# Combine on two row groups, bias in four 64x64 tiles, and down weights in 8 KB runs, in the mixture-of-experts part of one Trainium2 kernel

### Which function is being tuned?

```python
logits = hf @ router_w + router_b                 # 256 x 32
top_vals, top_idx = lax.top_k(logits, 4)
gates = jax.nn.softmax(top_vals, axis=-1)
# for each expert e, for the tokens routed to it:
gu = xblk @ w_gate_up[e] + b_gate_up[e]           # 1024 -> 2048
x_glu, x_lin = jnp.split(gu, 2, axis=-1)
x_glu = jnp.minimum(x_glu, 7.0)
x_lin = jnp.clip(x_lin, -7.0, 7.0)
act = x_glu * jax.nn.sigmoid(1.702 * x_glu) * (x_lin + 1.0)
yb = act @ w_down[e] + b_down[e]                  # 1024 -> 1024
# y[token] += gate * yb, and at the end
h = layer_norm(2 ** 0.25 * h + y)
```

### What does the change do?

Four things change together.

- `combine` uses the 64 rows that count: `GT` holds the transposed gates as they come, 128 rows, and the matmul for output half hf takes rows 64 hf to 64 hf + 63 of both `GT` and `ysb`. ScalarE makes one copy in place of two, and POOL's zero fills go away.
- The bias takes 64 of the 128 rows of `sel4` and `bgu`: blocks 0 and 1 lie in rows 0 to 63, blocks 2 and 3 in rows 64 to 127. The order is 0, 2, 1, 3. The wait for the selection stands ahead of the last gate/up piece, and no longer ahead of the bias.
- The rows of the down weights are dealt anew: in each half of 512 rows partition p gets rows 4p to 4p + 3, and a load brings two adjacent rows of it, 8 KB in one run. The runs of neighbouring partitions start 16 KB apart in memory.
- So that the activations meet the right weight rows, the transposes before the down matmuls take every fourth column of `xl` as their weights.

```diff
-        GTz = attnT_m[:, :].rearrange("p (a f t) -> p a f t", a=2, f=2)
+        GT = attnT_m[:, 0:512].rearrange("p (a t) -> p a t", a=2)
...
         def dn_src(e, j):
-            return w_dn[e, 2 * j * P:2 * (j + 1) * P, :].rearrange("(k p) n -> p k n", p=P)
+            half = w_dn[e, (j // 2) * 512:(j // 2) * 512 + 512, :].rearrange("(p r) n -> p r n", r=4)
+            return half[:, 2 * (j % 2):2 * (j % 2) + 2, :]
...
-                    sp.dma_start(dn_ring[:, 2 * j:2 * j + 2, :],
-                                 w_dn[bass.ds(e, 1), 2 * j * P:2 * (j + 1) * P, :].rearrange("o (k p) n -> p (o k) n", p=P)).then_inc(dn_loaded[j], 16)
+                    half = w_dn[bass.ds(e, 1), (j // 2) * 512:(j // 2) * 512 + 512, :].rearrange("o (p r) n -> (o p) r n", r=4)
+                    sp.dma_start(dn_ring[:, 2 * j:2 * j + 2, :], half[:, 2 * (j % 2):2 * (j % 2) + 2, :]).then_inc(dn_loaded[j], 16)
...
-                    act.activation(GTz[0:64, a, 0, :], psY[0:64, 0:256], ACT.Copy).then_inc(gt_ready, 1)
-                    act.activation(GTz[64:128, a, 1, :], psY[64:128, 0:256], ACT.Copy).then_inc(gt_ready, 1)
+                    act.activation(GT[:, a, :], psY[:, 0:256], ACT.Copy).then_inc(gt_ready, 1)
...
-            pool.memset(GTz[0:64, :, 1, :], 0.0).then_inc(gtz_zero, 1)
-            pool.wait_ge(gtz_zero, 1)
-            pool.memset(GTz[64:128, :, 0, :], 0.0).then_inc(gtz_zero, 1)
-            pool.wait_ge(gtz_zero, 2)
...
-                        pe.matmul(ps[2 * tt + hf][:, :], GTz[:, a, hf, tt * P:(tt + 1) * P], ysb, start=False, stop=False, skip_group_check=True).then_inc(combined, 1)
+                        rows_of_half = slice(64 * hf, 64 * hf + 64)
+                        pe.matmul(ps[2 * tt + hf][:, :], GT[rows_of_half, a, tt * P:(tt + 1) * P], ysb[rows_of_half, :],
+                                  start=False, stop=False, skip_group_check=True).then_inc(combined, 1)
...
                         pe.wait_ge(gu_loaded[a][k], it * 16 + 16)
+                        if i == KD - 1:
+                            pe.wait_ge(sel_ready, n + 1)
...
-                    pe.wait_ge(sel_ready, n + 1)
-                    for q in range(4):
+                    for q in (0, 2, 1, 3):
                         bank, hf = (psA, psB)[q // 2], q % 2
-                        ins = pe.matmul(bank[64 * hf:64 * hf + 64, :], sel4[a][:, q, :], bgu, start=False, stop=True, skip_group_check=True)
+                        rows_of_two = slice(64 * (q // 2), 64 * (q // 2) + 64)
+                        ins = pe.matmul(bank[64 * hf:64 * hf + 64, :], sel4[a][rows_of_two, q, :], bgu[rows_of_two, :],
+                                        start=False, stop=True, skip_group_check=True)
...
-                        ins = pe.transpose(psY[:, j * P:(j + 1) * P], xl[:, j * P:(j + 1) * P], ident)
+                        ins = pe.transpose(psY[:, j * P:(j + 1) * P], xl[:, j::4], ident)
```

More of the change, by code:

```diff
@@ L180, in trunk_and_moe @@
         slots_ready, count_ready, pad_ready = sem("slots_ready"), sem("count_ready"), sem("pad_ready")
-        gtz_zero = sem("gtz_zero")
         p_ready, gather_psum, xt_ready = sem("p_ready"), sem("gather_psum"), sem("xt_ready")
@@ L1202, in combine @@
                 pe.wait_ge(y_ready, n + 1)
-                pe.wait_ge(gt_ready, n * 2 + 2)
+                pe.wait_ge(gt_ready, n + 1)
                 for tt in range(TT):
                     for hf in range(2):
-                        pe.matmul(ps[2 * tt + hf][:, :], GTz[:, a, hf, tt * P:(tt + 1) * P], ysb, start=False, stop=False, skip_group_check=True).then_inc(combined, 1)
+                        rows_of_half = slice(64 * hf, 64 * hf + 64)
+                        pe.matmul(ps[2 * tt + hf][:, :], GT[rows_of_half, a, tt * P:(tt + 1) * P], ysb[rows_of_half, :],
+                                  start=False, stop=False, skip_group_check=True).then_inc(combined, 1)
             def pair_work(it, first=False):
@@ L1241, in pair_work @@
                     if a == 1:
-                        if first:
-                            pe.wait_ge(gtz_zero, 2)
                         combine(0, n - 1)
```

### What does the profiler show before the change?

One profiled execution on the slowest core, in us unless ns is written; L12 is line 12 of the kernel. 1 busy time (PEld: TensorE's weight loads), 2 busy tenths in 40 slices (PEclk: granted clock), 3 DMA queues, 4 the chain that ended last, 5 costly groups with the idle time before them and its releaser, 6 DMA issues.

```text
span 1207.1 us, 13899 instructions
## 1 busy us (share of the span) xinstructions
PE 1146.2 (95%) x5396; PEld 538.7 (45%) x5396; DVE 307.6 (25%) x586; ACT 157.3 (13%) x293; POOL 61.3 (5%) x82
## 2 busy tenths in 40 slices
PE   6999999899999999999999999999999999999996
PEld 5788885533333333333333333333333333333332
DVE  5899653511111111111111111111111111111114
ACT  4222400111010101010101010101010101010100
POOL 4000040300000000000000000000000000000000
PEclk9999999999999999999999999999999999999998
DMA  9643876499999999999999999999999996999990
GB/s 347 187 139 132 328 256 260 185 366 419 418 417 418 418 418 417 418 418 417 418 417 418 418 417 418 418 418 418 418 418 418 417 418 241 385 417 416 418 378 36
DMA packets 88855, 438.06 MB, mean 363 GB/s; under 512 B 8224, under 2 KB 9376, under 8 KB 56064
## 3 DMA queue, kind: packets, MB, share of 16 engines
q1 hardware_dynamic: 87840, 435.14, 89.4%
q0 software_dynamic: 704, 2.49, 0.7%
q10 hardware_dynamic: 288, 0.12, 0.0%
HBM read 436.67 MB, written 1.05 MB: 363 GB/s over the span
## 4 chain that ended last, share of the span: by engine, by line
PE 84%; DVE 12%; ACT 2%; issue 1%; DMA 0%; SPq 0%; DVEq 0%; POOL 0%
PE ps L1220 37%; PE ps L1259 19%; PE ps L1206 9%; PE ps L967 5%; PE ps L1229 5%; PE ps L1157 3%; PE ps L1111 2%; ACT mid L453 2%; PE ps L1252 1%; DVE mid L698 1%; PE ps L1059 1%; DVE wide L910 1%; DVE wide L913 1%; DVE wide L906 1%; DVE mid L688 1%
## 5 line engine op out<-in xcount | busy, mean ns | idle before, releaser
L1220 PE MATMUL ps<-gu_ring,hT_mem 128*64 128x512 f32 x2048 | 445.8, 593 | 0.0
L1220 PEld LDWEIGHTS ps<-gu_ring,hT_mem 128*64 128x64 f32 x2048 | 148.1, 137 | 292.2 <-issue 292.1
L1259 PE MATMUL ps<-dn_ring,mid 128*64 128x512 f32 x1024 | 226.8, 595 | 24.3 <-ACT mid L453 24.3
L906 DVE TENSOR_SCALAR wide<-ps 128x512 f32<-128x512 f32 x32 | 22.1, 691 | 515.2 <-PE ps L1229 515.2
L1259 PEld LDWEIGHTS ps<-dn_ring,mid 128*64 128x64 f32 x1024 | 73.0, 137 | 157.6 <-issue 155.7
L1206 PE MATMUL ps<-mid,attnT 128*128 128x512 f32 x256 | 115.2, 593 | 0.0
L445 ACT ACTIVATE wide<-wide 128x512 f32<-128x512 f32 x32 | 20.2, 630 | 643.9 <-DVE wide L906 643.9
L967 PE MATMUL ps<-hT_mem,gu_ring 128*128 128x256 f32 x448 | 99.6, 382 | 0.0
L915 DVE COPY mid<-ps 128x512 f32<-128x512 f32 x32 | 22.1, 691 | 289.4 <-PE ps L1259 289.4
L967 PEld LDWEIGHTS ps<-hT_mem,gu_ring 128*128 128x128 f32 x448 | 84.2, 190 | 14.2 <-issue 2.1
L1157 PEld LDWEIGHTS ps<-Pm,h 128*128 128x128 f32 x544 | 65.1, 196 | 13.5 <-issue 13.5
(11 more groups left out here) (197 smaller groups left out, 614.6 us busy)
## 6 DMA issues: line engine op xcount, KB each, us to landing
gu_ring<-in_w_gu_dram SPq DMA_DIRECT2D x256, 1024.0 KB, 14.1
dn_ring<-in_w_dn_dram SPq DMA_DIRECT2D x128, 1024.0 KB, 11.5
gu_ring<-in_w_in_dram SPq DMA_DIRECT2D x16, 1024.0 KB, 9.9
gu_ring<-in_w_o_dram SPq DMA_DIRECT2D x4, 1024.0 KB, 6.2
gu_ring<-in_w_glu_dram SPq DMA_DIRECT2D x2, 1024.0 KB, 5.9
gu_ring<-in_w_us_dram SPq DMA_DIRECT2D x2, 1024.0 KB, 5.9
gu_ring<-in_w_ua_dram SPq DMA_DIRECT2D x2, 1024.0 KB, 6.7
mid<-in_lnrows_dram POOLq DMA_DIRECT2D x3, 512.0 KB, 5.2
```

The costliest lines, as they stand in the source:

```text
L906: dve.tensor_scalar(xg, psA[:, :], LIMIT, None, ALU.min).then_inc(xg_ready, 1)
L1220: ins = pe.matmul(bank[64 * hf:64 * hf + 64, :], XT[:, k, CAP * a:CAP * a + CAP], gu_ring[:, a, k, q * 512:(q + 1) * 512], start=(i == 0), ...
L1259: ins = pe.matmul(psY[64 * hf:64 * hf + 64, :], actT[:, k % 4, CAP * (k // 4):CAP * (k // 4) + CAP], dn_ring[:, k, hf * 512:(hf + 1) * 512 ...
```

### How fast was the old version?

| | before |
|---|---|
| median of three runs | 1210.28 us |
| lowest, highest | 1208.54, 1211.18 us |
| span of the profiled execution | 1207.1 us |
| TensorE busy | 1146.2 us (95%) |
| VectorE, ScalarE, GpSimd busy | 307.6, 157.3, 61.3 us |
| read from memory | 436.67 MB, 363 GB/s over the span |
| gate/up matmuls, L1220 | 2048 records, 445.8 us |
| down matmuls, L1259 | 1024 records, 226.8 us |
| combine, L1206 | 256 records, 115.2 us |
| bias, L1229 | 256 records, 60.5 us |

### What happened to the run time?

Run time went down by 2.5%.

The changed kernel takes 1179.76 us (median of four runs, 1179.34 to 1181.63) where the kernel before takes 1210.73 in the same comparison. The ratio is 0.9751 with a 95% interval of 0.9737 to 0.9765, so the kernel is 31 us faster. The forecast was 1180 us.

A forecast was written before the change was run, and what follows sets the result against it. TensorE was taken as the bound, DMA 0.5% behind. Terms -0.66 (expert 0's bias), -6.7 (runs), -12.0 (lead), -10.5 (last pairs) and 0 (end) total -29.9: span 1207.1 to 1177.2, plus 3.2 gives 1180 us; range 1170 to 1193.

The forecast's parts named there:

- runs, up to expert 25: Down-weight loads in 8 KB runs: 0.27 us less per expert, -6.7 us over experts 1 to 25.
- lead used up, and expert 0's shorter bias: Expert 25's down matmuls end 2.2 us after the last landing, -12.0 us; expert 0's loads released earlier, -0.66 us.
- three last pairs: Experts 26 to 31: TensorE sets the pace again, 3 x 3.51 = -10.5 us.
- Which engine binds where: DMA's stream binds until the swap at expert 25 (59.8 us a pair), TensorE in experts 26 to 31 (56.5).
- Row groups: Combine and bias on 64-row tiles side by side: combine -1.71 us, bias -0.86 us, each shape change +0.2 us.
- side remark: TensorE's pair: without the cost of tile shape changes, 0.8 us per pair better and the end 2 us earlier.
- The stride: Transposes before the down matmuls, weights read in 16-byte steps: taken as 0, bounds 0 and 1.7 us per expert.
- slower rival: Strided transpose weight loads over 0.58 us make TensorE bind throughout; at 1 us per load, 1264 us; 3%.
- The lead: DMA's head start over TensorE: a faster TensorE alone would run into DMA after a few pairs.
- The clock: Waits for down loads might halve TensorE's clock for 3.4 us; into the last six experts, +10: 1190 us; 5%.
- Its own signs: Profile signs of being wrong: 4 KB down packets, 60 us pairs, 3.6 us combine, loads over 200 ns, clock below 1.
- The median: Median of the runs put 3.2 us above the span of 1177.2 us, giving 1180 us.

The follow-up runs named there:

- row groups alone: The changed kernel with the down loads (4 KB runs) and the transposes on adjacent columns of the kernel before: 1187.12 us, ratio 0.9809.
- Taking DMA away: The changed kernel with gate/up loads of experts 2 to 31 bringing only the first half of each row: 1158.19 us, ratio 0.957.

### Why was the prediction right, point by point?

| step | predicted | measured | from |
|---|---|---|---|
| TensorE's pair, after the change | 56.5 us | 56.62 us | chain, 315.34 to 371.96 |
| DMA's pair | 59.8 us | 59.68 us | chain, 635.72 to 695.40 |
| runs, up to expert 25 | -6.7 us | -6.0 us | row groups alone against the changed kernel |
| lead used up, and expert 0's shorter bias | -12.7 us | -12.4 us | 1012.68 - 234.61 against 1001.38 - 235.66 (row groups alone) |
| expert 25's down end, from expert 0's start | -19.4 us | -18.4 us | 1012.68 - 234.61 against 995.45 - 235.79 |
| three last pairs | -10.5 us | -10.1 us | 3 x (59.98 - 56.62) |
| after the last down matmul | 0 | 0 | 14.5 us in both |
| start of expert 0 in the profiled execution | 0 | +1.2 us | 234.61 against 235.79 |
| span | -29.9 us | -27.3 us | 1207.1 to 1179.8 |

**Which engine binds where** was right, and the pair of runs with one half of the change each shows it: +2 us and -23 us alone, -31 together. Taking DMA away gives 56.6 us pairs throughout. The waits came out at 3.1 us per pair for the predicted 3.3, all of them in the odd expert and not "at each down load".

**Row groups.** The bias block and the combine block came out as put: 1.06 and 1.92 us in the chain for 0.86 + 0.2 and 1.71 + 0.2. So four 64x64 tiles do run at once, for which no row had stood, and the price of a change of tile shape taken from the trunk held for other shapes. Per pair, with the stride in all of them, the bias gives 60.11 - 58.73 = 1.38 us (predicted 1.32) and the combine 60.11 - 57.97 = 2.14 (predicted 0.68 + 1.51 = 2.19), together 3.5, the predicted 3.51. The cover was read rightly too: in the odd expert the transposes now wait 0.65 us for VectorE, where 1.31 - 0.68 = 0.63 of the combine's saving was put as lost. One side remark of the prediction doesn't add up: without the price of the shape changes its sum per pair is 0.6 us better (-0.86 - 0.86 - 0.68 - 1.71 = -4.11), and not 0.8.

**The stride** was put at 0 and costs 0.18 us per pair. The step's argument failed, that VectorE and ScalarE dictate the start and a load stands there anyway: the loads come after the last VectorE step and before ScalarE's copy, in line. The weight load went from 140 to 211 ns; the bound used in the slower rival, 580 ns, is far off. The argument against that rival, that an operand is read one number per cycle anyway, doesn't follow from its number either: 256 columns in 0.214 us are 2 cycles of 2.4 GHz per column, and that is the streamed operand and not the weights, whose load did grow with the step. (The Trainium skill's page "SBUF — State Buffer", Door 1, lets fp32 step over four numbers for free and has a penalty for each new 16-byte line; the loads with a step of just 16 bytes took half as long again, so on this load the penalty is the part that the trace bears out.)

**The lead** was read too small in one respect: "a few pairs" were five. The first down load in the chain is issued at 549.74, and TensorE waits for its pieces from 567 us on, in expert 11. For the sum it made no difference, because DMA is full either way, and what counts is where the stream stands at expert 25.

**The clock** did what its rival feared, where it cost nothing. Windows of the changed kernel in one of the waits for a down load:

```profile
624.00:627.00 3.00, 2.14 (x12) 0.88 (x8) 1.84 (x3) 1.47 (x4) 0.00 (x0) 1.00 1.02 426
627.00:630.00 3.00, 1.74 (x4) 0.53 (x6) 0.00 (x0) 0.41 (x1) 0.00 (x0) 0.64 1.00 418
630.00:633.00 3.00, 3.00 (x14) 0.88 (x10) 0.00 (x0) 0.00 (x0) 0.00 (x0) 0.79 1.02 423
```

TensorE was busy for 2.14 us of the first window and 1.74 us of the second; within the second the granted clock fell from 2.4 to 1.2 GHz, and it stayed there into the third: (0.36 + 0.21) x 3 / 0.5 = 3.4 us, by the shares of these rows. It is back at 1.00 in 633:636. This did not happen "in every expert": of the eight waits from 567 us on it fell in every second one (near 628, 747, 867 and 986), while in the others, just as long, it stayed at 1.00. In each case TensorE was waiting for DMA anyway, and the pairs with and without the fall are alike (59.6 to 59.7 us). In 1040:1160, where TensorE binds, the granted clock is 1.00.

**Its own signs.** Of the signs that it named for being wrong, two showed: loads of the transposes' weights over 200 ns (211), and a granted clock below 1. Both were real and both small: the first costs TensorE 0.18 us per pair, the second nothing that the chain shows.

**The median.** 1180 was the span, 1177.2, plus the 3.2 us between the median and the profiled span of the kernel before. But in every run that has both numbers the time is 1.8 to 1.95 us above the span of the same execution (1181.63 and 1179.8, for one), so some 1.3 us of the 3.2 only say that the profiled execution of the kernel before was a fast one. The profiled execution of the changed kernel was the slowest of its four; the others' spans are 1177.5, 1177.8 and 1178.0, within 1 us of the forecast 1177.2. So the span was met, the offset was some 1.3 us too large, and that the median came out within 0.3 us is in part luck. For the same reason the difference of the profiled spans, 27.3 us, is smaller than that of the medians, 31.0, with the predicted 29.9 between them.

### What carries over to other kernels?

Where two limits lie close together, find the pace of each by itself (the period of the chain, the drift of the landing times) before pricing an edit: an edit on one side is worth only the distance to the other, and an edit on the other side is worth nothing alone. After such a change look at what was arranged for the old bound; here an order of loads whose hole had cost nothing was now worth 5 us. And an access pattern that pays for a layout elsewhere should be priced where it stands in line, not by its size.

### What did the runs show of the hardware?

- Packets of 4, 8 and 16 KB: 4 KB alone 410 GB/s, 8 KB alone 421; with 16 KB for the down weights the mixed stream rose from 422 to 424.
- Four float32 matmuls of 512 columns on 64x64 tiles take 1.06 us in the chain (before, on 128x64 tiles, two at a time: 1.72). The combine's four, on 64x128 tiles, two side by side, take 1.92 us for 3.44. A change of tile shape costs some 0.2 us, an estimate from 1.06 - 0.86 and 1.92 - 1.71.
- The weight load of a float32 transpose, 128 columns, takes 140 ns when they are adjacent and 211 ns with a step of 16 bytes. The figure is the transposes' own: the combine's weight loads of 128 adjacent columns take 190 ns in the kernel before.
- The granted clock fell to half for about 3.4 us in four of eight like waits for DMA (3.1 us in four parts), and stayed full in the other four.
